# A recurrence with 64x64 products on halves of the partitions, two chunks side by side

### What does this kernel compute?

```python
def _wkv_step(S, inp):
    r, w, k, v, kk, bb = inp
    sa = jnp.einsum("bhij,bhj->bhi", S, kk)
    S = S * w[:, :, None, :] - sa[..., None] * bb[:, :, None, :] + v[..., None] * k[:, :, None, :]
    return S, jnp.einsum("bhij,bhj->bhi", S, r)
...
    wkv_t, y = lax.scan(_wkv_step, wkv0.astype(f32), xs)
```

### What was edited?

The products of the recurrence are made for each head and chunk by itself, 64x64 on the partitions of that head, straight from the operands `al`, `be`, `ka`, `v3`; the padded operands and GpSimd's work on them are gone. A tile of two chunks passes the levels at once, the two chunks side by side in the columns of each head. The state is 64 columns wide instead of 128, and is added in TensorE (a product with the identity) instead of on VectorE. The last part still goes chunk by chunk. The share of the recurrence in the weaving table is smaller, and a stage counts 42 positions per tile instead of 78.

```diff
-... "ch": (250, 125), ...
+... "ch": (165, 85), ...
-    ... 78 * n + 4 ...
+    ... CT * n + 4 ...          (CT = 42)
...
+            def heads(out, lhsT, rhs, ks=(0, 1), start=True, stop=True):
+                for k in ks:
+                    for h in head:
+                        z = mm(out[h, half[k]], lhsT[h, half[k]], rhs[h, half[k]], start=start, stop=stop)
+                return z
...
-            for c in range(prompt(q) // CH):
+            for c in range(BLOCK_TILES[q]):
...
-                    z = mm(bank[0][:, l, :], self.bb[:, l, :], self.ab[:, l, :], start=True, stop=True)
+                    z = heads(bank[0][:, l, :], be[:, l, tok], al[:, l, tok])
...
-                        z = e.transpose(bank[4 + n % 2][:, l, :], x[:, l, :], self.ident[:])
+                        for k in half:
+                            for h in head:
+                                z = mm(bank[4 + n % 2][h, l, k], x[:, l, tok][h, k], self.ident[h, h], start=True,
+                                       stop=True)
...
-                            z = mm(b_p[h][:, l % 2, :], self.alv[:, (NL * C + n) % 2, l, :], x_of(l), start=True,
-                                   stop=True)
+                            z = heads(b_p[h][:, l % 2, :], self.alv[:, (NL * J + n) % 2, l, :], x_of(l))
...
-                                mm(bank[1 + h][:, l % 2, :], y_of(l), p_, start=True, stop=True)
-                            z = mm(bank[1 + h][:, 2 + l % 2, :], p_, y_of(l), start=True, stop=True)
+                                heads(bank[1 + h][:, l % 2, :], y_of(l), p_)
+                            z = heads(bank[1 + h][:, 2 + l % 2, :], p_, y_of(l))
...
+                for k in range(2):
+                    yield A + 31 + 4 * k
...
+                    for l in range(NP4):
+                        for h in head:
+                            z = mm(bank[3 * k][h, l, half[k]], self.apt[h, l, half[k]], self.st[h, l, :], start=False,
+                                   stop=l == NP4 - 1)
+                    z.then_inc(self.c_sa, 1)
+                    for l in range(NP4):
+                        for h in head:
+                            mm(bank[2][h, l, half[k]], self.st[h, l, :], rh[:, l, tok][h, half[k]], start=False,
+                               stop=False)
+                            mm(bank[1 + 4 * k][h, l, half[k]], self.ident[h, h], self.st[h, l, :], start=False, stop=False)
...
-                ch(e.tensor_tensor(self.stt[:], bank[1][:], self.st[:], ALU.add))
-                ch.settle()
-                e.wait_ge(self.c_y, C + 1)
-                e.tensor_tensor(self.st[:], self.stt[:], over(self.cqs[:, :, c], P), ALU.mult
-                                ).then_inc(self.c_st, 1)
+                    e.tensor_tensor(self.st[:], bank[1 + 4 * k][:, :, k * CH:(k + 1) * CH],
+                                    over(self.cqs[:, :, 2 * c + k], HD), ALU.mult).then_inc(self.c_st, 1)
...
-                for src, dst in ((al, self.ab), (be, self.bb), (ka, self.kb), (v3, self.vb)):
-                    for h in range(2):
-                        mine = self.headones[:, h * HD:(h + 1) * HD].unsqueeze(1).to_broadcast([P, NP4, CH])
-                        e.tensor_tensor(dst[:, :, h * CH:(h + 1) * CH], src[:, :, cols], mine, ALU.mult
-                                        ).then_inc(self.c_built, 1)
```

More of the change, by code:

```diff
@@ L95, in lengths @@
     n = BLOCK_TILES[q]
-    return dict(zip(NAMES, (10, 66, 32 * n + 6, 30 * last(q), 45, 78 * n + 4, 60 * last(q), 15, 56, 40, 84)))
+    return dict(zip(NAMES, (10, 66, 32 * n + 6, 30 * last(q), 45, CT * n + 4, 60 * last(q), 15, 56, 40, 84)))
 START = []
@@ L523, in buffers @@
             big = lambda n: s1(n, P, NP4, P)
-            self.r1, self.nsa, self.stt, self.apt = (big("ch_" + n) for n in ("r1", "nsa", "state", "apt"))
-            self.ab, self.bb, self.kb, self.vb = (big("ch_" + n) for n in ("ab", "bb", "kb", "vb"))
+            self.r1, self.nsa, self.apt = (big("ch_" + n) for n in ("r1", "nsa", "apt"))
+            big("space_2")
             self.araw = big("ch_araw")
@@ L708, in stages_sp @@
                     for l in range(NP4):
-                        e.dma_start(o["prompt_wkv"][2 * l + h], self.st[part, l, part]).then_inc(self.wkv_out, 16)
-            yield from self.fenced(e, q, "ch", S["ch"] + 78 * BLOCK_TILES[q] + 2)
+                        e.dma_start(o["prompt_wkv"][2 * l + h], self.st[part, l, :]).then_inc(self.wkv_out, 16)
+            yield from self.fenced(e, q, "ch", S["ch"] + CT * BLOCK_TILES[q] + 2)
             if last(q):
@@ L948, in front_pe @@
             yield from self.fenced(e, q, "el", S["el"] + 43)
-            rh = four(self.big, N, 3)
+            al, be, ka, rh = (four(self.big, N, n) for n in range(4))
             bank = [fb[:, n, :].rearrange("p (l w) -> p l w", l=NP4) for n in range(FB)]
@@ L954, in front_pe @@
                    fb[:, 3, 0:2 * P].rearrange("p (l w) -> p l w", l=2))
-            b_y = fb[:, 2, 0:NP4 * CH].rearrange("p (l w) -> p l w", l=NP4)
             x_of = lambda l: self.XY[l // 2][:, l % 2, :]
             y_of = lambda l: self.XY[l // 2][:, 2 + l % 2, :]
-            for c in range(prompt(q) // CH):
-                C, A = FIRST_TILE[q] * P // CH + c, S["ch"] + 39 * c
-                rho = lambda l: rh[:, l, c * CH:(c + 1) * CH]
+            head = [slice(h * HD, (h + 1) * HD) for h in range(2)]
@@ L961, in front_pe @@
+            half = [slice(k * CH, (k + 1) * CH) for k in range(2)]
+            def heads(out, lhsT, rhs, ks=(0, 1), start=True, stop=True):
[4 more added lines that the diff above has]
+            for c in range(BLOCK_TILES[q]):
+                J, A = FIRST_TILE[q] + c, S["ch"] + CT * c
+                tok = slice(c * P, (c + 1) * P)
                 yield A + 2
-                e.wait_ge(self.c_built, 8 * (C + 1))
@@ L963, in front_pe @@
-                e.wait_ge(self.c_nsa, C)
+                e.wait_ge(self.c_nsa, 2 * J)
                 for l in range(NP4):
-                    z = mm(bank[0][:, l, :], self.bb[:, l, :], self.ab[:, l, :], start=True, stop=True)
+                    z = heads(bank[0][:, l, :], be[:, l, tok], al[:, l, tok])
                 z.then_inc(self.c_gram, 1)
-                e.wait_ge(self.c_st, C)
+                e.wait_ge(self.c_st, 2 * J)
                 for l in range(NP4):
-                    z = mm(bank[1][:, l, :], self.ab[:, l, :], self.bb[:, l, :], start=True, stop=True)
+                    z = heads(bank[1][:, l, :], al[:, l, tok], be[:, l, tok])
@@ L970, in front_pe @@
                 z.then_inc(self.c_gram, 1)
                 yield A + 3.5
-                e.wait_ge(self.c_yby, C)
+                e.wait_ge(self.c_yby, J)
                 for l in range(NP4):
-                    z = mm(bank[2][:, l, :], self.kb[:, l, :], self.ab[:, l, :], start=True, stop=True)
+                    z = heads(bank[2][:, l, :], ka[:, l, tok], al[:, l, tok])
                 z.then_inc(self.c_gram, 1)
                 for l in range(NP4):
-                    mm(bank[3][:, l, 0:CH], self.bb[:, l, :], rho(l), start=True, stop=True)
-                    z = mm(bank[3][:, l, CH:P], self.kb[:, l, :], rho(l), start=True, stop=True)
+                    z = heads(bank[3][:, l, :], be[:, l, tok], rh[:, l, tok])
@@ L988, in front_pe @@
                     yield A + 8 + 4 * n
-                    e.wait_ge(self.c_level, NL * C + n + 1)
+                    e.wait_ge(self.c_level, NL * J + n + 1)
                     if n == 0:
-                        e.wait_ge(self.c_masked, 4 * (C + 1))
+                        e.wait_ge(self.c_masked, 5 * J + 4)
                     for h in range(2):
                         if n:
-                            e.wait_ge(self.c_xyby[h], NL * C + n)
+                            e.wait_ge(self.c_xyby[h], NL * J + n)
                         for l in (2 * h, 2 * h + 1):
-                            z = mm(b_p[h][:, l % 2, :], self.alv[:, (NL * C + n) % 2, l, :], x_of(l), start=True,
-                                   stop=True)
+                            z = heads(b_p[h][:, l % 2, :], self.alv[:, (NL * J + n) % 2, l, :], x_of(l))
                         z.then_inc(self.c_p[h], 1)
+                    if n == 0:
+                        yield A + 9
+                        e.wait_ge(self.c_tby, 4 * J + 3)
+                        for l in range(NP4):
+                            z = heads(bank[4][:, l, :], ka[:, l, tok], rh[:, l, tok])
+                        z.then_inc(self.c_gram, 1)
+                    if n == 1:
+                        yield A + 13
+                        e.wait_ge(self.c_tby, 4 * (J + 1))
+                        for l in range(NP4):
+                            z = heads(bank[5][:, l, :], self.bt[:, l, :], self.vTc[:, l, :])
+                        z.then_inc(self.c_r1, 1)
                     yield A + 10 + 4 * n
                     for h in range(2):
-                        e.wait_ge(self.c_pby[h], NL * C + n + 1)
```

(132 more changed lines are left out.)

47 lines of the change are left out of this document (12 added, 35 removed).

### Where does the old version spend its time?

One profiled execution on the slowest core, in us unless ns is written; L12 is line 12 of the kernel. 1 busy time (PEld: TensorE's weight loads), 2 busy tenths in 40 slices (PEclk: granted clock), 3 DMA queues, 4 the chain that ended last, 5 costly groups with the idle time before them and its releaser, 6 DMA issues.

```text
span 4079.0 us, 42422 instructions
## 1 busy us (share of the span) xinstructions
PE 3146.9 (77%) x13113; PEld 2107.1 (52%) x13113; DVE 2887.5 (71%) x5771; ACT 1522.9 (37%) x4071; POOL 1524.0 (37%) x1346
## 2 busy tenths in 40 slices
PE   6767758985977899877878798868668778776666
PEld 5756547764734667455536565546335456442221
DVE  2313778655887889766878788678668677587676
ACT  3212433332454345323553345234443235233232
POOL 0101254112336653322355533324355443334443
PEclk8888779998988999888989999979789779888988
DMA  4178745788997899999988899999879889999998
GB/s 150 33 254 303 272 178 191 271 325 339 394 358 294 344 368 418 395 388 366 402 331 345 349 374 420 393 379 415 331 280 379 344 339 406 393 420 420 413 421 333
DMA packets 262963, 1379.80 MB, mean 338 GB/s; under 512 B 33913, under 2 KB 70521, under 8 KB 126402
## 3 DMA queue, kind: packets, MB, share of 16 engines
q0 software_dynamic: 152064, 1107.36, 67.4%
q1 hardware_dynamic: 110674, 269.74, 17.9%
HBM read 1345.31 MB, written 32.70 MB: 338 GB/s over the span
## 4 chain that ended last, share of the span: by engine, by line
PE 35%; DMA 25%; DVE 17%; issue 8%; POOL 5%; ACT 4%; SPq 1%; DVEq 0%; POOLq 0%; ACTq 0%
DMA ring<-in_uv_dram,expert_id 16%; PE acc L2316 10%; DMA weights_in<-in_w_all_dram 6%; PE front L814 5%; PE front L1070 5%; DVE ring L2203 5%; DVE y_dve L2102 3%; PE front L1125 3%; POOL ring L2077 2%; PE front L1088 2%; DMA score_rows<-score_out 2%; PE front L1006 1%; DMA s_unit<-score_rows 1%; PE front L795 1%; PE front L996 1%
## 5 line engine op out<-in xcount | busy, mean ns | idle before, releaser
L2077 POOL DMA_INDIRECT ring<-in_uv_dram,expert_id x1056 | 1237.3, 1172 | 2368.6 <-PE acc L2316 1327.2
L2203 DVE CUSTOM_DVE_ANT_0 ring<-ring,h_tile 128x1024 f32<-128x1024 f32 x1056 | 1296.2, 1244 | 362.1 <-DMA ring<-in_uv_dram,expert_id 291.6
L2316 PE MATMUL acc<-ring,diag 128*128 128x512 f32 (+1 forms) x2460 | 1277.2, 660 | 268.6 <-ACT diag L2281 177.1
L2316 PEld LDWEIGHTS acc<-ring,diag 128*128 128x128 f32 (+1 forms) x2460 | 483.2, 207 | 848.7 <-issue 485.5
L2102 DVE SCALAR_TENSOR_TENSOR y_dve<-ring,weights,y_dve 128x1024 f32<-128x1024 f32 x432 | 566.7, 1312 | 59.4 <-ACT weights L2269 49.0
L2263 ACT ACTIVATE acts<-dots 128x2 f32<-128x2 f32 x528 | 107.3, 203 | 861.6 <-DVE dots L2203 802.2
L814 PE MATMUL front<-hT,weights_in 128*128 128x257 f32 (+6 forms) x1600 | 311.5, 352 | 27.8 <-DVE hT L1533 23.0
L1125 PE MATMUL front<-h2T,weights_in 128*128 128x256 f32 (+2 forms) x1280 | 266.9, 367 | 65.6 <-DMA weights_in<-in_w_all_dram 64.2
L814 PEld LDWEIGHTS front<-hT,weights_in 128*128 128x128 f32 (+2 forms) x1600 | 267.1, 192 | 83.5 <-DVE hT L1533 26.2
L1125 PEld LDWEIGHTS front<-h2T,weights_in 128*128 128x128 f32 x1280 | 231.7, 211 | 109.4 <-issue 86.5
L2269 ACT ACTIVATE weights<-acts,gate 128x1 f32<-128x1 f32 x1056 | 254.1, 288 | 17.2
(11 more groups left out here) (347 smaller groups left out, 4162.5 us busy)
## 6 DMA issues: line engine op xcount, KB each, us to landing
weights_in<-in_w_all_dram SPq DMA_DIRECT2D x340, 512.0 KB, 8.5
ring<-in_uv_dram,expert_id POOLq DMA_INDIRECT x1056, 11.6
s_unit<-score_rows SPq DMA_DIRECT2D x66, 128.0 KB, 10.2
score_rows<-score_out SPq DMA_DIRECT2D x64, 128.0 KB, 9.6
sub_keys<-in_sub_keys_dram SPq DMA_DIRECT2D x5, 1024.0 KB, 19.7
h_tile<-in_final_g_dram SPq DMA_DIRECT2D x9, 512.0 KB, 8.2
x_rows<-in_x_dram SPq DMA_DIRECT2D x8, 512.0 KB, 12.8
x_rows<-x_rows SPq DMA_DIRECT2D x8, 512.0 KB, 10.4
```

Of the source, the lines that this page charges most:

```text
L2077: e.indirect_dma_start(out=self.ring[:, kk % RING, :], out_offset=None, in_=self.i["uv"], in_offset=bass.IndirectOffsetOnAxis(ap=self.idx[ ...
L2203: n = e.tensor_tensor_reduce(part, part, self.hrow[:, m % 2, :], 1.0, 0.0, ALU.mult, ALU.add, self.dot[:, z, k:k + 1])
L2316: z = e.matmul(self.acc[0:n, d, :], self.diag[:, (at - 1) % 4, 0:n], self.ring[:, kk % RING, D + d * 512:D + (d + 1) * 512], start=first, ...
```

### How long did it take before?

| | |
|---|---|
| time, median of 3 runs | 4082.61 us (4077.95 to 4084.01) |
| span of the profiled execution | 4079.0 us |
| TensorE matmul busy | 3146.9 us, 77%, 13113 records |
| VectorE busy | 2887.5 us, 71% |
| ScalarE busy | 1522.9 us, 37% |
| GpSimd busy | 1524.0 us, 37% |
| DMA | 1379.80 MB, mean 338 GB/s |
| chain that ended last | PE 35%, DMA 25%, DVE 17%, issue 8%, POOL 5%, ACT 4% |

### Did it help?

New time over old: 0.9509, so faster.

The changed kernel takes 3878.13 us (3876.08 to 3888.33, 4 runs) against 4080.28 us of the kernel before in the same series: ratio 0.9509, 95% interval 0.9494 to 0.9524. That is 202 us less, where 95 were forecast and 3890 was the lower end of the range. The profiled execution spans 3874.3 us.

A forecast was written before the change was run, and what follows sets the result against it. It took TensorE to limit the first block's recurrence, shared engines and nearly full DMA the later blocks. Gains of 12, 40, 15, 15 and 8 us, about 90, plus a little for GpSimd, gave 3985 us, range 3890 to 4090.

The forecast's parts named there:

- TensorE's products for a tile: Recurrence: 1056 small records per tile take 45 us against 57, between 72 one after another and 36 fully overlapped.
- a little: Whole kernel: GpSimd loses its builds, so its gathers no longer wait behind them; a small unsized gain beyond about 90 us.
- little more than the DMA's idle tenth: Later blocks: gain left after expert slots move into DMA-full stages, 15 us each for two, 8 for the last.
- The first block gains 12 us: First block, recurrence running alone: about 12 us gained, from TensorE taking 45 us against 57.
- The second block gains 40 us: Second block, with its DMA at 0.56: about 40 of 185 us gained.
- In the later blocks the stage shrinks by 60 us: Later blocks: the stage shrinks by perhaps 60 us, but nine or so expert slots move into stages whose DMA is full.
- Vector and scalar work nearly halves: Recurrence, per pair of chunks: 12 of 24.9 us of VectorE and 9 of 19.6 us of ScalarE go.
- The strongest way to the other side: Recurrence: heads' products do not overlap, TensorE needs 72 us instead of 57 per tile, kernel about 4140 us; slower 0.14.

### Why was the prediction wrong?

The direction and the place were right; the size was half of what came, 95 against 202 us. Three terms of the sum were too small:

- TensorE's products for a tile were taken at 45 us and took 36.
- The freed GpSimd was put at "a little"; its work, put back alone, cost 47 us.
- For the last three blocks the sum let "little more than the DMA's idle tenth" remain, 15, 15 and 8 us. They gained 34, 44 and 41 us, with the longer stretches behind them counted in. That is 81 of the 113 us by which the gains of the five blocks (203 us) passed the sum of their terms (90 us).

The main cause of the gain is that the 64x64 products of the two heads, which sit on different quarters of the array, overlap on TensorE. With the same products ordered so that all of one head come before the other's, 109 of the 202 us were lost. With that order in the last three blocks alone, where the clock stayed at 0.96 to 1.00, 37 us (by the ratios) to 46 us (by the plain times) were lost. The rest of the 109 was lost in the first two blocks, where the clock was lower as well, and there overlap and clock are not separated.

At a nearly equal clock (0.94 and 0.92, third block) such a record costs 52 ns in that order and 36 ns when the heads alternate. A pair of chunks then needs 1056 x 52 = 55 us in the one case and 1056 x 36 = 38 us in the other, and the 457 wide records that the forecast counted took 57.4 us before. So smaller products alone bring TensorE hardly anything; alternating quarters does. Whether it is the products or the loads of their weights that overlap, the runs do not separate.

Point by point:

- *"I take 45 us against 57" of TensorE for a tile.* This step failed. It set a value between no overlap (72 us) and full overlap (36 us); the trace after shows 36.05 us, the full one. The Trainium skill, "TensorE: Matmul & The Clock Gate", section "Part 3: Packing small matmuls — row/col tiling", says that products at different tile positions of the array run concurrently; the trace agrees, with 29 ns from record to record where eight on one quarter had come to 68. Both other ends of this step were off, too. Without the overlap a record costs 52 ns and not 68 at the higher clock. And the 457 records before are those of a stretch that begins 4 us behind the first product; a tile has 480 (3840 in the trace for eight tiles).
- *The first block gains 12 us.* Its recurrence gained 36 (79 to 43 us), and the stretch behind it took 9 us more. TensorE's busy time fell by 27 us (65.5 to 38.1), and the time in which it waited by 9 us. The sum had left the waits out: the longest was that for GpSimd's first builds. In the kernel before, these run from 112.5 to 118 us, and TensorE starts behind them at half clock (0.50 from 118 to 122 us).

```profile
112.51 1.40 POOL L1937 TENSOR_TENSOR ch_ab<-big,headones 128x256 f32<-128x256 f32 x2 [2.29 <-SPq L569]
...
118.09 2.05 PE L965 MATMUL front<-ch_ab,ch_bb 128*128 128x128 f32 x8 [7.33 <-issue]
```

  (timeline of the kernel before: start us, us, group, idle before.)
- *The second block gains 40 us.* Its recurrence went from 185 to 112 us, and the stretch to the third took 16 us more; 57 net.
- *In the later blocks the stage shrinks by 60 us, nine slots move out of it, and little more than the DMA's idle tenth is left, 15 us each for two and 8 for the last.* This step failed in its size; its mechanism held, as the DMA engines did become the limit, at 0.99 to 1.01. The third and fourth stage shrank by 74 and 81 us. The charge for the slots was right: nine slots are 18 fetches, 45 us or 2.5 us each, and 17 and 12 more fetches made the following stretches 40 and 37 us longer, 2.4 and 3.1 us each. Too small was the room on the DMA engines. With the table's shares of before put back into the changed kernel (79 fetches in the stage, 80 before), the third stage went from 249 to 212 us and from 352 to 408 GB/s. That is 16% more bytes a second where the busy share rose by a tenth. Even the idle tenth alone, 0.11 of the 225 us that the sum read, would have been 25 us and not 15. The kernel before had moved 421 GB/s in its best fortieth of the span; at that rate the 249 us would be 208. A busy share below one says that there is room, and the rate of the best stretch says how much.
- *"A little" for the freed GpSimd.* This term was mis-sized too. With its multiplications put back into buffers that nothing reads, 47 us were lost: the DMA share of the third recurrence fell from 0.99 to 0.89, and VectorE's dot products took 1305 instead of 1222 ns. GpSimd issues the gathers, so the first is likely its delay; that was not tried by itself.
- *Vector and scalar work nearly halves, 12 and 9 us less for a tile.* This held: VectorE fell from 26.3 to 13.3 us and ScalarE from 22.7 to 13.5 us in the first recurrence. What it is worth is less plain: with the level chain's part made twice again (45 and 31 us more busy time) the kernel lost only 18 us.
- *The strongest way to the other side, 4140 us if the heads do not overlap.* With the overlap taken away the kernel still took 3987 us. At 52 ns a record TensorE's time for a tile is then about that of before, and not 15 us more, and the relief of GpSimd and of the vector engines stays.

With one head first, the builds and the doubled level work together the kernel took 4032 us, 149 of the 202 us back. The other 50 us were not taken apart. The weaving table had no part in it: with the shares of before the changed kernel took 3880.9 us, against 3878.13.

### What carries over to other kernels?

Two products that fill a quarter of TensorE each are worth splitting only if neighbours in the queue sit on different quarters: order the loop so that partitions alternate, and read the distance from record to record, not the duration, to see whether they overlap. Work on GpSimd that looks off the path can still go with a lower gather rate and a slower VectorE beside it (47 us here), so price it by the stage's DMA rate. And where the stage will end at the DMA engines, take the floor from the rate of the kernel's best stretch, not from one less the busy share.

### What was not expected of the hardware?

- With products on one quarter at a time, TensorE stayed at half clock for some 60 us although it was busy without a pause: in the first block, from 130 to 150 us for one, 20.00 of 20.00 us busy at a granted clock of 0.50, which is 1.2 GHz. With the heads alternating, the clock went from 0.50 to 1.00 early in the stage. Kernel after the change, three stretches:

```profile
106.00:113.00 7.00, 4.04 (x46) 3.78 (x48) 2.79 (x3) 0.00 (x0) 2.67 (x3) 0.50 0.21 77
113.00:118.00 5.00, 5.00 (x138) 5.00 (x136) 3.13 (x7) 0.61 (x2) 0.00 (x0) 0.75 0.01 3
118.00:122.00 4.00, 4.00 (x144) 4.00 (x142) 2.10 (x5) 2.32 (x4) 0.00 (x0) 1.00 0.01 4
```

  The order alone does not decide it. In the kernel with the order, the builds and the doubled level work all put back, the products come one head first as well, and the clock rose some 20 us into the stage:

```profile
128.00:133.00 5.00, 5.00 (x63) 5.00 (x62) 0.00 (x0) 1.17 (x2) 0.00 (x0) 0.50 0.00 0
133.00:138.00 5.00, 5.00 (x101) 5.00 (x100) 3.31 (x7) 0.58 (x1) 0.00 (x0) 0.79 0.02 3
138.00:143.00 5.00, 4.52 (x98) 4.38 (x94) 1.83 (x5) 2.15 (x4) 0.00 (x0) 1.00 0.01 3
```

  What made it rise there is open. Of the 109 us that the order cost, 37 to 46 were lost in the last three blocks, at clocks of 0.96 to 1.00; the rest belongs to the first two, where the clock had stood at 0.61 and 0.79.
- Beside GpSimd's builds, VectorE's masks, with both inputs in SBUF, took 839 instead of 684 ns, while the subtractions of the same chain, with one input in PSUM, kept their 413 to 415 ns. The Trainium skill, "SBUF — State Buffer", section "SBUF: two separate sides", says that a VectorE operation with two SBUF inputs shares a port pair with a GpSimd operation that reads SBUF; the two groups agree. Single masks show it more plainly: in the third recurrence the three that began during a build took 1.20 to 1.21 us, the other seven 0.68 or 0.69. In the kernel before the masks of that stage fell between the builds, and none took more than 0.72 us.
